# Attention bias by VectorE instead of TensorE, exponentials queued, transposes a block later, conv in two banks

## The edit

The score matmuls stand alone, and VectorE adds the bias B (f32) to two banks in PSUM. The two key halves of a block are issued apart, with a conv unit between them. The exponentials go into a list and are issued behind the copy of the next conv unit. The transposes of a block are issued one step later, ahead of the first conv unit, and the last normalisation of a block is put off by a step too (`att_N`). While there are attention blocks left, conv uses banks 4 and 5 alone. The conv squares are issued with the last conv units, the scaling by the norm in four operations instead of one group with one signal, and the output projection's second half in two parts.

```diff
-            need("bias")
-            S.op("dve", lambda e: e.tensor_copy(out=BH[:], in_=eb[:]), ...)
-            S.op("dve", lambda e: e.tensor_tensor(out=eb[:], in0=eb[:], in1=BH[:], op=ALU.subtract), ...)
-            S.op("dve", lambda e: e.tensor_copy(out=BL[:], in_=eb[:]), ...)
+            for jc in range(2):
+                S.op("dve", lambda e, jc=jc: e.scalar_tensor_tensor(out=B[:, jc, :], in0=eb[:, jc, :], scalar=8.0, in1=mk[:, jc, :],
+                                                                    op0=ALU.mult, op1=ALU.add), ...)
...
-                return bankM() if pool == "M" else bankS()
+                return bankM()
...
# conv_uc, behind the copy of u
+                if t != "h":
+                    exp_now()
...
# conv_by, behind the copy of the gate
+                exp_now()
...
# conv_norm_B: one operation each
-                def cmul(e):
-                    for i in range(4):
+                for i in range(4):
+                    S.op("dve", lambda e, i=i: e.scalar_tensor_tensor(
+                        out=mix[:, 4 + i, tsl(t)], in0=conv[:, i, tsl(t)], ...
...
-            def att_A(lb):
+            def att_A(lb, jc):
...
-                        for kv_ in range(2):
-                            b = ba + kv_
-                            e.matmul(ps[b], lhsT=identb[:], rhs=BH[:, jc, kv_ * 512:(kv_ + 1) * 512], start=False, stop=False)
-                            inst = e.matmul(ps[b], lhsT=identb[:], rhs=BL[:, jc, kv_ * 512:(kv_ + 1) * 512], start=False, stop=True)
...
+                while len(exps) > 1:
+                    exp_now()
+                ba = 2 * jc
...
+                S.op("dve", lambda e: e.tensor_tensor(out=psall[:, ba:ba + 2, :], in0=psall[:, ba:ba + 2, :],
+                                                      in1=B[:, jc, :].rearrange("p (a b) -> p a b", a=2), op=ALU.add),
+                     reads=[PB(ba, ba + 1), B.k(jc)], writes=[PB(ba, ba + 1)])
+                exps.append(lambda jc=jc: S.op("act", lambda e: e.activation(out=pT[:, pb, 2 * jc:2 * jc + 2, :], in_=psall[:, ba:ba + 2, :],
+                                                                       func=AF.Exp, scale=0.125), ...
+
+            def exp_now():
+                if exps:
+                    exps.pop(0)()
...
# the end of att_B becomes a function of its own
+            def att_N(lb):
...
             def u_by(i, t, last):
                 conv_by(i, t, cs_[i])
+                if i == 3:
+                    conv_norm_A(t)
...
             for step in range(nsteps):
+                todo = ((step + 1) * ncu) // nsteps - (step * ncu) // nsteps
                 if step < nb_:
-                    att_A(step)
+                    att_A(step, 0)
                 else:
                     cwide[0] = True
-                for _ in range(((step + 1) * ncu) // nsteps - (step * ncu) // nsteps):
+                    while exps:
+                        exp_now()
+                if 3 <= step:
+                    att_C(step - 3)
+                if 2 <= step:
+                    att_N(step - 2)
+                if units:
+                    units.pop(0)()
+                if step < nb_:
+                    att_A(step, 1)
+                for _ in range(todo - 1):
                     if units:
                         units.pop(0)()
-                if 2 <= step:
-                    att_C(step - 2)
                 if 1 <= step < nb_ + 1:
+                    while len(exps) > 1:
+                        exp_now()
                     att_B(step - 1)
                 drain(1)
+            att_C(nb_ - 1)
             while units:
                 units.pop(0)()
-            conv_norm_A(0)
-            conv_norm_A(1)
...
-                kcs = range(4) if half == 0 else range(4, 8)
+                for kcs in ((range(4),) if half == 0 else (range(4, 6), range(6, 8))):
...
-                    jobs.append((x, o, t, 6 + t, o == 0, o == 7, (done0, done1)[t] if o == 7 else None, 2))
+                    jobs.append((x, o, t, 6 + t, o == 0, o == 7, (done0, done1)[t] if o == 7 else None, 4 if t == 0 and o < 6 else 2))
 
             def row_flush():
                 sq_step(2)
-                flush_pend(2)
+                flush_pend(4)
                 tick()
```

More of the change, by code:

```diff
@@ L277, in mk_a_mix @@
             ns["vaug"] = M.take(e, "vaug_sb", [128, 9, 2, 128], BF16)
+            ns["B"] = M.take(e, "B_sb", [128, 2, 1024], F32)
             ns["uS"] = M.take(e, "uS_sb", [128, 2, 512], F32)
@@ L280, in mk_a_mix @@
             ns["pT"] = M.take(e, "pT_sb", [128, 2, 4, 512], BF16)
-            ns["BH"] = M.take(e, "BH_sb", [128, 2, 1024], BF16)
-            ns["BL"] = M.take(e, "BL_sb", [128, 2, 1024], BF16)
             ns["atmp"] = M.take(e, "atmp_sb", [128, 2, 512], F32)
@@ L318, in build_program @@
         cuT, vaug, uS, bS, pT = ns["cuT"], ns["vaug"], ns["uS"], ns["bS"], ns["pT"]
-        BH, BL, atmp, anf, anb = ns["BH"], ns["BL"], ns["atmp"], ns["anf"], ns["anb"]
+        B, atmp, anf, anb = ns["B"], ns["atmp"], ns["anf"], ns["anb"]
         xh, identf, hsl = ns["xh"], ns["identf"], ns["hsl"]
@@ L1040, in mixer @@
             qs(0)
-            need("bias")
-            S.op("dve", lambda e: e.tensor_copy(out=BH[:], in_=eb[:]), reads=[eb.k()], writes=[BH.k()])
-            S.op("dve", lambda e: e.tensor_tensor(out=eb[:], in0=eb[:], in1=BH[:], op=ALU.subtract), reads=[eb.k(), BH.k()], writes=[eb.k()])
-            S.op("dve", lambda e: e.tensor_copy(out=BL[:], in_=eb[:]), reads=[eb.k()], writes=[BL.k()])
+            for jc in range(2):
+                S.op("dve", lambda e, jc=jc: e.scalar_tensor_tensor(out=B[:, jc, :], in0=eb[:, jc, :], scalar=8.0, in1=mk[:, jc, :],
+                                                                    op0=ALU.mult, op1=ALU.add),
+                     reads=[eb.k(jc), mk.k(jc)], writes=[B.k(jc)])
             if st == 0:
@@ L1107, in conv_norm_B @@
                 rstd_of(b, 512, 1.0 / 512, r)
-                def cmul(e):
-                    for i in range(4):
[L1111 to L1115, removed]
+                for i in range(4):
+                    S.op("dve", lambda e, i=i: e.scalar_tensor_tensor(
+                        out=mix[:, 4 + i, tsl(t)], in0=conv[:, i, tsl(t)], scalar=gains[:, G_CONVN + i:G_CONVN + i + 1], in1=r[:],
+                        op0=ALU.mult, op1=ALU.mult),
+                        reads=[conv.k(i, tsl(t)), r.k(), gains.k()], writes=[mix.k(4 + i, tsl(t))])
             if st == 0:
@@ L1120, in mixer @@
             pbs = {}
-            def att_A(lb):
-                pb = att_n[0] % 2
-                att_n[0] += 1
-                pbs[lb] = pb
-                q0 = lb * 128
[L1127 to L1132, removed]
-                        for kv_ in range(2):
-                            b = ba + kv_
[L1135 to L1138, removed]
-                            e.matmul(ps[b], lhsT=identb[:], rhs=BH[:, jc, kv_ * 512:(kv_ + 1) * 512], start=False, stop=False)
-                            inst = e.matmul(ps[b], lhsT=identb[:], rhs=BL[:, jc, kv_ * 512:(kv_ + 1) * 512], start=False, stop=True)
[L1141 to L1146, removed]
@@ new lines, in mixer, with mms @@
+            exps = []
+            def att_A(lb, jc):
+                if jc == 0:
+                    pbs[lb] = att_n[0] % 2
+                    att_n[0] += 1
+                while len(exps) > 1:
+                    exp_now()
+                pb = pbs[lb]
+                q0 = lb * 128
+                ba = 2 * jc
+                kcol = (lb + jc) * 128
+                def mms(e):
+                    for kv_ in range(2):
+                        inst = e.matmul(ps[ba + kv_].rearrange("p (c q) -> p c q", c=4), lhsT=kT[kv_ * 64:(kv_ + 1) * 64, kcol:kcol + 128],
+                                        rhs=qT[kv_ * 64:(kv_ + 1) * 64, 0:4, q0:q0 + 128], start=True, stop=True)
+                    return inst
+                S.op("pe", mms, reads=[kT.k(slice(kcol, kcol + 128)), qT.k(slice(None), slice(q0, q0 + 128))], writes=[PB(ba, ba + 1)])
+                S.op("dve", lambda e: e.tensor_tensor(out=psall[:, ba:ba + 2, :], in0=psall[:, ba:ba + 2, :],
+                                                      in1=B[:, jc, :].rearrange("p (a b) -> p a b", a=2), op=ALU.add),
+                     reads=[PB(ba, ba + 1), B.k(jc)], writes=[PB(ba, ba + 1)])
+                exps.append(lambda jc=jc: S.op("act", lambda e: e.activation(out=pT[:, pb, 2 * jc:2 * jc + 2, :], in_=psall[:, ba:ba + 2, :],
+                                                                       func=AF.Exp, scale=0.125),
+                                         reads=[PB(ba, ba + 1)], writes=[pT.k(pb, slice(2 * jc, 2 * jc + 2))]))
@@ L1182, in att_B @@
                 S.op("act", lambda e: e.activation(out=s_[:, 2:3], in_=s_[:, 1:2], func=AF.Exp, scale=-0.5), reads=[s_.k()], writes=[s_.k()])
+            def att_N(lb):
+                pb = pbs[lb]
+                s_ = sm[pb]
```

(9 more changed lines are left out.)

## What the kernel has to compute

```python
x = x + 0.5 * swiglu(rms_norm(x, ffn1_norm[l]), ffn1_w_gate[l], ffn1_w_up[l], ffn1_w_down[l])
h = rms_norm(x, mix_norm[l])
z = h @ w_in[l]                                          # (B,S,IN_COLS)
q, k, v, u, gate_b, gate_c = jnp.split(z, IN_SPLITS, axis=-1)
attn = sliding_window_sink_attention(q, k, v, attn_sinks[l], rel_bias_table)
conv = gate_b * causal_short_conv(gate_c * u, conv_w[l])  # (B,S,CONV_DIM)
mixed = jnp.concatenate([rms_norm(attn, attn_out_norm[l]),
                         rms_norm(conv, conv_out_norm[l])], axis=-1)
x = x + mixed @ w_out[l]
x = x + 0.5 * swiglu(rms_norm(x, ffn2_norm[l]), ffn2_w_gate[l], ffn2_w_up[l], ffn2_w_down[l])
return rms_norm(x, final_norm)
```

```python
scores = jnp.einsum('bnqhgd,bnjhd->bnhgqj', qb, kb) * (HEAD_DIM ** -0.5)
scores = jnp.where(valid, scores + bias, -jnp.inf)
p = jnp.exp(scores - m)
denom = jnp.sum(p, axis=-1, keepdims=True) + jnp.exp(sink - m)
```

## Baseline

| | before |
|---|---|
| time, median of 3 | 1224.03 us (1222.75 to 1225.24) |
| profiled execution | 1223.74 us, span 1222.1 us |
| TensorE matmul busy | 1140.3 us (93%) |
| VectorE busy | 735.9 us (60%) |
| ScalarE busy | 481.5 us (39%) |
| chain that ended last | PE 78%, DVE 7%, DMA 6%, issue 4%, ACT 3% |

### Its profile

One profiled execution on the slowest core, in us unless ns is written; L12 is line 12 of the kernel. 1 busy time (PEld: TensorE's weight loads), 2 busy tenths in 40 slices (PEclk: granted clock), 3 DMA queues, 4 the chain that ended last, 5 costly groups with the idle time before them and its releaser, 6 DMA issues.

```text
span 1222.1 us, 18339 instructions; the slowest of 8 cores (1211.1 to 1222.1 us)
## 1 busy us (share of the span) xinstructions
PE 1140.3 (93%) x6012; PEld 525.2 (43%) x6012; DVE 735.9 (60%) x1359; ACT 481.5 (39%) x827; POOL 98.6 (8%) x182
## 2 busy tenths in 40 slices
PE   3999999999998989999998999999999898999995
PEld 0445555445444434444443444444444333444442
DVE  2466658453335686677474778764434577675944
ACT  4344442123344445453415454312344444544112
POOL 1000001010000001011010110101100001010110
PEclk9999999999999999999999999999999999999998
DMA  8544545559111339546264556754921134545553
GB/s 187 106 82 76 82 82 109 86 88 164 32 25 18 53 63 218 99 76 102 48 104 82 106 121 139 138 134 77 171 42 18 18 52 72 102 77 93 78 95 138
DMA packets 36859, 111.63 MB, mean 91 GB/s; under 512 B 3616, under 2 KB 13984, under 8 KB 36000
## 3 DMA queue, kind: packets, MB, share of 16 engines
q0 software_dynamic: 31584, 88.62, 43.7%
q1 hardware_dynamic: 4752, 20.78, 5.0%
q10 hardware_dynamic: 432, 1.07, 0.3%
HBM read 190.67 MB, written 8.39 MB: 163 GB/s over the span
## 4 chain that ended last, share of the span: by engine, by line
PE 78%; DVE 7%; DMA 6%; issue 4%; ACT 3%; DVEq 0%; POOL 0%; SPq 0%; ACTq 0%; POOLq 0%
PE psall L584 37%; PE psall L851 13%; PE psall L984 10%; PE psall L1255 4%; DMA w_sb<-wf 3%; PE psall L814 3%; PE psall L596 2%; PE psall L549 2%; PE psall L707 2%; DMA w_sb<-wm 2%; DVE w_sb L380 1%; DMA x_sb<-xs 1%; PE psall L1139 1%; PE psall L1140 1%; DVE u_sb L515 1%
## 5 line engine op out<-in xcount | busy, mean ns | idle before, releaser
L584 PE MATMUL psall<-hq_sb,w_sb 128*128 128x512 bf16 x1344 | 308.8, 380 | 10.5 <-DMA w_sb<-wf 3.9
L584 PE MATMUL psall<-ht_sb,w_sb 128*128 128x512 bf16 x1008 | 232.7, 379 | 12.9 <-DVE w_sb L380 6.7
L584 PEld LDWEIGHTS psall<-hq_sb,w_sb 128*128 128x128 bf16 x1344 | 129.7, 98 | 175.3 <-issue 25.9
L380 DVE TENSOR_TENSOR w_sb<-w_sb 128x512 bf16<-128x512 bf16 (+1 forms) x480 | 185.8, 414 | 22.9 <-DMA w_sb<-wf 2.2
L515 DVE TENSOR_TENSOR u_sb<-psall,u_sb 128x512 f32<-128x512 f32 x168 | 115.9, 691 | 122.3 <-ACT u_sb L512 105.6
L363 POOL DMA_DIRECT2D w_sb<-wf x148 | 82.8, 560 | 971.8 <-DVE a_sb L526 311.7
L584 PEld LDWEIGHTS psall<-ht_sb,w_sb 128*128 128x128 bf16 x1008 | 95.8, 98 | 135.5 <-issue 26.4
L512 ACT ACTIVATE u_sb<-psall 128x512 f32<-128x512 f32 x168 | 100.3, 597 | 133.7 <-PE psall L584 126.9
L542 ACT ACTIVATE sq_sb<-x_sb 128x512 bf16<-128x512 f32 x112 | 68.0, 627 | 193.5 <-DVE x_sb L718 141.5
L984 PE MATMUL psall<-hq_sb,w_sb 128*128 128x512 bf16 x544 | 126.3, 386 | 6.7 <-DMA w_sb<-wm 3.4
L851 PE MATMUL psall<-a_sb,w_sb 128*128 128x512 bf16 x528 | 122.4, 379 | 2.2 <-DVE x_sb L718 1.7
(11 more groups left out here) (100 smaller groups left out, 881.3 us busy)
## 6 DMA issues: line engine op xcount, KB each, us to landing
w_sb<-wf POOLq DMA_DIRECT2D x128, 512.0 KB, 7.0
w_sb<-wm POOLq DMA_DIRECT2D x16, 768.0 KB, 15.0
outT<-x_sb SPq DMA_DIRECT2D x16, 512.0 KB, 3.8
w_sb<-wf POOLq DMA_DIRECT2D x20, 384.0 KB, 8.3
x_sb<-xs SPq DMA_DIRECT2D x2, 2048.0 KB, 20.3
x_sb<-xs SPq DMA_DIRECT2D x6, 512.0 KB, 14.3
eb_sb<-biasT SPq DMA_DIRECT2D x2, 1024.0 KB, 6.6
mk_sb<-maskT SPq DMA_DIRECT2D x2, 1024.0 KB, 12.1
```

What stands on the lines that cost most here:

```text
L380: S.op("dve", lambda e: e.tensor_tensor(out=w[:, o, 0:c], in0=w[:, i0, 0:c], in1=w[:, i1, 0:c], op=op), reads=[w.k(i0, slice(0, c)), w.k(i ...
L584: inst = e.matmul(ps[b], lhsT=w[:, wi, c * 128:(c + 1) * 128], rhs=h_op(which, c)[0], start=(start and c == 0), stop=(c == 3), skip_group_ ...
```

## On the chip

The kernel now needs 0.58% less time.

The changed kernel takes 1215.95 us (median of 4, 1215.5 to 1217.26) against 1224.1 us (median of 4). Against all seven runs of the kernel before, median 1223.1 us, the ratio is 0.9942, 95% interval 0.993 to 0.9955. It is faster by 7 to 8 us, where 17.5 us were forecast.

What follows compares the result with a forecast made beforehand. The prediction took TensorE to bound the kernel nearly everywhere, both attention stretches included. It summed 1224 - 27.6 (bias matmuls) + 13 (new waits) - 3 (given back) = 1206.4 us and predicted 1206.5 us, range 1199 to 1218.

Steps and rivals of the forecast that it cites:

- work taken from TensorE there is worth its full length: Both attention stretches: TensorE busy 77.6 of 84.1 and 75.1 of 81.5 us, so 27.6 us removed are all on the path.
- The price of a bias matmul: Attention blocks: 128 bias matmuls with 512 columns, 0.216 us each from start to start, 27.6 us leave TensorE.
- VectorE has room: Attention stretches: 32 additions of about 1.3 us, 21 us per stage, put VectorE at 51 to 58 of roughly 70 us.
- The new waits: 16 attention blocks at 0.6 us each and 16 gate units at little less: 13 us together, against savings from reordering.
- the one long wait and its half-speed time: A 1.9 us wait for an exponential, after which the clock stood at 0.50, may go; part of 3 us.
- The strongest way to slower: VectorE's order paces each of 16 blocks, TensorE idles over 2 us in each, clock halves: about 1233 us; slower 0.07.
- The 3 us given back: The 1.9 us exponential wait may go, and split conv scaling shortens the output projection's start: 3 us in all.

## Review

### Why the prediction was wrong

**The main cause.** The 128 bias matmuls had covered waits of TensorE, so taking them away was not worth their full length. TensorE's matmul time at full clock fell by the forecast 27 us, but 23.5 us came back as idle time and as time at half its clock. On the slowest core, whose span went from 1222.1 to 1214.7 us, the sum is:

| term | forecast | measured |
|---|---|---|
| matmul time gone, two stretches at full clock | -27.6 | -27.2 (13.6 in the second stretch, taken twice) |
| new idle time of TensorE | +13 | +18.5 (6.5 to 16.8 and 5.3 to 13.5 us) |
| half speed in the first stretch | part of -3 | +5.0 (13.6 less the 8.6 us by which its busy time fell) |
| output projections | part of -3 | -3.2 (35.8 to 34.5 and 33.9 us) |
| everything else | 0 | -0.5 |
| sum | -17.6 | -7.4 |

**The step that failed: "work taken from TensorE there is worth its full length".** The prediction read this from TensorE being busy for 92% of the attention stretches, and put 27.6 us on the path. Two kernels between before and after part the change into three steps:

| step, in this order | time, us | change, us |
|---|---|---|
| new order, conv in two banks, projection in parts; bias still on TensorE | 1223.9 to 1231.5 | +7.6 |
| the bias matmuls taken away, no additions (scores without bias and mask) | 1231.5 to 1212.1 | -19.4 |
| the additions on VectorE put in | 1212.1 to 1216.0 | +3.9 |

The matmuls were worth 19.4 us, 8.2 us less than forecast, and this is most of the miss of 9.4 us. In the two stretches their removal brought 2.3 and 2.2 us of idle time (11.3 to 13.6 and 8.3 to 10.5 us), and the clock of the first one fell from 0.98 to 0.90, so that its busy time fell by 9.1 and not by 13.6 us. In the first stretch the waits for the exponential grew from 5.5 to 6.1 us, those for ScalarE's copy of u from 4.1 to 4.9 us and those for the transposes' copy from 1.5 to 2.5 us. What covered a chain of the other engines turns into a wait for that chain. The rest, order and additions together, cost 11.5 us where the prediction had 13 less 3. The prices hold for this order of the steps; in the old order of the kernel the additions cost far more.

**The price of a bias matmul: right.** The prediction took 0.216 us, the distance of two starts, and not the 0.38 us that the profile shows as the length of one. The second stretch confirms it, 74.35 to 60.73 us of matmul time, or 0.213 us for each of 64.

**VectorE has room: right, but it does not settle the cost.** An addition of 128x1024 took 1.22 us, and VectorE is busy for 47.7 of 85.6 and 47.3 of 74.2 us. The prediction had it at up to 58 us, from the window that held part of an output projection. Yet its place in the queue decides. With only the bias moved and the old order kept, the kernel took 1267.5 us, 44 us more than before: there the additions stand behind a normalisation that waits 1.61 us for ScalarE, exponentials and a score bank wait for the additions, and TensorE idles for 34.7 and 30.2 us. The prediction set the reordering against its costs as a saving of unknown size; it is worth 52 us once the bias is on VectorE, while with the bias on TensorE it costs 7.6 us (1231.5 against 1223.9 us).

**The new waits: the mechanism partly right, the size off, 18.5 us for 13.** The 13 us were not worked out to the end: 0.6 us at each of 16 blocks and little less at each of 16 gate units are up to 19 us, and the saving that was set against them had no price. The prediction named VectorE's additions in front of the transposes' copy, in two banks that conv shares with the transposes. Both are there, but neither alone is the main cause. Without the additions 3.2 and 3.0 us of the idle time went. With the transposes in a bank of their own, in a kernel that also leaves out the sums of the exponentials, the whole took 1213.9 us, 2 us less. The order and the banks had brought 4.8 and 3.0 us while the bias was still on TensorE, and the lost cover the 2.3 and 2.2 us above.

**Where it showed: a unit without cover, and the clock.** The prediction spread its wait evenly and expected the one long wait and its half-speed time to go. Instead the waits piled up in the first stretch, which has four conv units for the halo, each with two times eight matmuls of two columns; eight last 0.34 us. In the new order three of the units stand right behind transposes, and there TensorE waited 2.98, 2.08 and 3.99 us, until 322.15, 344.74 and 370.92 us. In the rows of the changed kernel (core 1; window, busy times, clock before the last two columns) the clock falls within the first and the third of these waits and right behind the second:

```profile
315.00:320.00 5.00, 2.86 (x37) 1.52 (x35) 3.75 (x9) 2.83 (x6) 0.00 (x0) 1.00 0.00 0
320.00:321.00 1.00, 0.00 (x0) 0.00 (x0) 1.00 (x2) 0.63 (x2) 0.00 (x0) 1.00 0.00 0
321.00:322.00 1.00, 0.00 (x0) 0.00 (x0) 1.00 (x2) 0.52 (x4) 0.00 (x0) 0.54 0.00 0
325.00:330.00 5.00, 5.00 (x18) 1.76 (x17) 1.19 (x2) 1.51 (x2) 0.00 (x0) 0.71 0.00 0
...
344.00:345.00 1.00, 0.26 (x9) 0.29 (x10) 1.00 (x3) 0.33 (x3) 0.00 (x0) 0.98 0.00 0
345.00:346.00 1.00, 1.00 (x6) 0.34 (x4) 0.34 (x2) 0.00 (x0) 0.00 (x0) 0.50 0.00 0
...
368.00:369.00 1.00, 0.00 (x0) 0.00 (x0) 0.96 (x3) 0.54 (x2) 0.00 (x0) 0.93 0.00 0
369.00:370.00 1.00, 0.00 (x0) 0.00 (x0) 0.03 (x1) 0.82 (x5) 0.00 (x0) 0.50 0.00 0
```

Then TensorE is busy without a break at 1.2 GHz for some microseconds, such as 18 matmuls in 5.00 us (clock 0.71) where the full clock does 23 (5.00 / 0.216). Without the halo units the stretch came down from 85.6 to 76.0 us and its clock rose to 0.98, and the kernel took 1208.2 us; with the transposes in their own bank too, both stretches took 71.3 us at full clock, and the kernel 1202.1 us. These two runs also leave out up to 2.7 us of small matmuls, and the kernel before was not run without its halo units, so they do not give the gain that the change would have had without them. The two stretches of each kernel give an estimate: the first is longer than the second by 4.4 us before (84.0 and 79.6 us) and by 11.4 us after (85.6 and 74.2 us). In the new order the difference was 4.8 us with the bias on TensorE and 9.7 us with the bias matmuls gone and no additions. So 7 us of the miss fell in the stretch with the halo units, and most of them came with the removal of the bias matmuls: this is largely the same time as the 8.2 us above, told by place.

The Trainium skill, TensorE: Matmul & The Clock Gate, section "A second HAM failure mode: psum-queue depth-cycling", describes a kernel whose short idle times between groups of matmuls, as it cycles through PSUM banks, drive the clock back and forth between its two levels. The trace agrees in that the clock fell and came back three times in the first stretch, with no wait over 4.0 us and 17.1 us at half speed; here each fall came with one of the three waits of over 2 us.

The strongest way to slower that the prediction named, idle time of over 2 us in every block with the clock at half, is much like what the bias moved alone in the old order did: 53 us of new idle time and mean clocks of 0.81 and 0.86, with 1267.5 us for the 1233 us that it was given.

**The 3 us given back: right in sum, partly by luck.** They were a wait of 1.9 us for an exponential, which was to go, and a shorter start of the output projection. That wait did not go: the three waits at the halo units are longer than it was. The output projections gained 1.3 and 1.9 us, which makes the 3 us by themselves. With the bias on TensorE in the new order they took the same 34.6 and 34.0 us, so this gain does not hang on the bias. Which of its edits brought it was not tried apart.

### What to carry to other kernels

Work that is taken from the busiest engine is worth its length only as far as nothing else was hidden behind it, here 19.4 of 27.6 us: list, for each bank, what the other engines do between two uses, and compare that chain with what is left on the busiest engine. Look at the shortest unit between two waits, not at the average one, since a unit of 0.34 us covers nothing and the clock can fall with its wait. When an elementwise step moves to an engine with an in-order queue, check what stands ahead of it there: the same swap was worth -15.5 us in one order (1231.5 to 1216.0 us) and +44 us in another.

### What the runs showed of the hardware

I had not expected how unevenly the clock answers to waits of a few microseconds. In the changed kernel the slowest core had 16.8 us of idle time in the first attention stretch, with single waits of 2.98, 2.08 and 3.99 us, and 17.1 us at 1.2 GHz. In the second stretch it had 13.5 us of idle time, no single wait over 2.3 us, and stayed at 2.4 GHz; the same stretch took 75.8 instead of 74.2 us on three other cores (0, 3 and 4), which had about 3.4 us at 1.2 GHz there. Cores 1 and 4 ran the same matmuls with the same wait of 2.27 us near the end of that stretch; on core 4 the clock fell right behind it, on core 1 it stayed up. With only the bias moved, 34.7 and 30.2 us of idle time, with waits of up to 5.9 us, went with mean clocks of 0.81 and 0.86. What exactly decides was not tried.
